# The first gather of the expert layer with the selection stationary, matmuls in TensorE's waits, and the round count on VectorE

### Which function is being tuned?

```python
def moe_ffn(x, w_router, b_router, w_gate, w_up, w_down):
    logits = (x @ w_router).astype(jnp.float32) + b_router.astype(jnp.float32)
    top_vals, top_idx = lax.top_k(logits, TOP_K)
    weights = jax.nn.softmax(top_vals, axis=-1)
    gates = jnp.sum(jax.nn.one_hot(top_idx, N_EXPERTS, dtype=jnp.float32) * weights[..., None], axis=-2)
    out = jnp.zeros_like(x)
    for e in range(N_EXPERTS):
        out = out + gates[..., e:e + 1].astype(x.dtype) * swiglu(x, w_gate[e], w_up[e], w_down[e])
    return out
# in each layer: h = h + concat(mixer, memory) @ w_out;  xn = rms_norm(h, gain);  h = h + ffn(xn)
# layer 0 has a dense ffn, layer 1 has moe_ffn; a final rms_norm ends the program
```

### Which lines change?

The first gather uses the selection as the stationary operand and the rows as 512 moving columns, into two S banks (eight matmuls); ScalarE and VectorE each copy one bank to `xfirst`, and eight transposes then fill the two T banks. `spin(n, ...)` issues n matmuls of 512 columns whose results nobody reads; 14 of them stand between the routing steps. VectorE computes the round count, which GpSimd did. GpSimd's sum of two halves and its scaling become one instruction, since ScalarE's squares are scaled now. ScalarE and VectorE split the first expert's first weight unit at other places in their order, and the lo part of the second row tile is made in two halves.

```diff
         iota = R3[:, 3072:3072 + P]
+        xfirst = R3[:, 2 * ECH:2 * ECH + D]
         sel_end = kr[:, 0].rearrange("p t s -> p (t s)")
...
+            def spin(n, bank, rows=xT[0]):
+                for _ in range(n):
+                    nc.tensor.matmul(bank[:, :], rows[:, 0:P], rows[:, 0:512], start=True, stop=True)
             rows_4()
...
             logits(1, 0)
+            spin(1, S[1])
             turn_h(1, 1)
+            spin(3, S[1])
+            logits(1, 1)
             pair, total = a_job(A_RT + 1), A[A_RT % 2][0][:, E:2 * E]
...
             nc.tensor.matmul(pair[1][:, 0:E], ones[:, :], mask[:, 0, :], start=True, stop=False)
-            nc.tensor.matmul(total, ones[:, :], mask[:, 0, :], start=True, stop=False)
-            logits(1, 1)
+            spin(5, S[1])
             pe.wait_ge(mask_done, 2)
...
                              ).then_inc(route_mm, 1)
-            nc.tensor.matmul(total, ones[:, :], mask[:, 1, :], start=False, stop=True
-                             ).then_inc(route_mm, 1)
-            def gather(tj):
-                for b in range(2):
-                    bank = t_job(tj + b)
-                    for i in range(4):
-                        d = 4 * b + i
-                        for n, (src, t) in enumerate(((xs[0], 0), (xs[1], 0), (xs[0], 1), (xs[1], 1))):
-                            if b == 0 and i == 0 and n == 3:
-                                pe.wait_ge(xs_done, NT)
-                            last = nc.tensor.matmul(bank[:, i * P:(i + 1) * P], src[:, t, d * P:(d + 1) * P],
-                                                    sel[:, t * P:(t + 1) * P], start=n == 0, stop=n == 3)
-                    last.then_inc(t_done, 1)
+            for t in range(NT):
+                last = nc.tensor.matmul(total, ones[:, :], mask[:, t, :], start=t == 0, stop=t == NT - 1)
+            last.then_inc(route_mm, 1)
+            spin(3, S[1])
+            for b in range(2):
+                bank, cols = s_job(S_GATHER + b), slice(b * 512, (b + 1) * 512)
+                for n, (src, t) in enumerate(((xs[0], 0), (xs[0], 1), (xs[1], 0), (xs[1], 1))):
+                    if b == 0 and n < 2:
+                        pe.wait_ge(xs_hi, t + 1)
+                        pe.wait_ge(sel_done, t + 1)
+                    if n == 2 and b == 0:
+                        pe.wait_ge(xs_done, 1)
+                    if n == 3:
+                        pe.wait_ge(xs_done, 2 + b)
+                    last = nc.tensor.matmul(bank[:, :], sel[:, t * P:(t + 1) * P], src[:, t, cols],
+                                            start=n == 0, stop=n == 3)
+                last.then_inc(row_mm, 1)
+            for b in range(2):
+                pe.wait_ge(s_free[(S_GATHER + b) % 2], S_GATHER // 2 + 1)
+                transposes(T_MOE + b, [xfirst[:, (4 * b + i) * P:(4 * b + i + 1) * P] for i in range(4)])
+            spin(2, A[A_RT % 2][1], wk[0])
...
-            pe.wait_ge(xs_done, 1)
-            pe.wait_ge(xs_hi, NT)
-            pe.wait_ge(sel_done, 1)
-            gather(T_MOE)
-            pe.wait_ge(sel_done, 2)
+            pe.wait_ge(sel_done, NT + 1)
             bank = s_job(S_MOE)
...
                 nc.scalar.activation(junk[:, half * 512:(half + 1) * 512], h[:, t, half * 512:(half + 1) * 512],
-                                     ACT.Square, accum_out=half_sum[:, t, half:half + 1]).then_inc(done, 1)
+                                     ACT.Square, scale=D ** -0.5, accum_out=half_sum[:, t, half:half + 1]
+                                     ).then_inc(done, 1)
...
             half_square(0, 1)
+            split(U_MOE, 0, (0,))
             rows_hi(0)
...
             router_in(1, 0)
-            split(U_MOE, 0, (0,))
+            split(U_MOE, 0, (1, 2))
             half_square(1, 1)
...
             rows_hi(1)
-            split(U_MOE, 0, (1, 2, 3))
-            act.wait_ge(rt_exp_in, 1)
-            nc.scalar.activation(r1[:, 3, :], r1[:, 2, :], ACT.Exp).then_inc(rt_exp, 1)
+            split(U_MOE, 0, (3,))
+            def first_rows():
+                act.wait_ge(row_mm, 1)
+                act_copy(xfirst[:, 0:512], S[S_GATHER % 2][:, :]).then_inc(s_free[S_GATHER % 2], 1)
...
+            first_rows()
             gathered_hi(T_MOE, 0)
             split(U_MOE + 1)
+            act.wait_ge(ahead_set, 1)
+            nc.scalar.activation(r1[:, 3, :], r1[:, 2, :], ACT.Exp).then_inc(rt_exp, 1)
             act.wait_ge(route_mm, NT)
...
-            def rows_lo(t):
+            def rows_lo(t, c0, n):
                 dve.wait_ge(xs_hi, t + 1)
-                nc.vector.scalar_tensor_tensor(xs[1][:, t, :], xn[:, t, :], rstd[:, N_FN[1], t:t + 1],
-                                               xs[0][:, t, :].bitcast(F32), ALU.mult, ALU.subtract
+                nc.vector.scalar_tensor_tensor(xs[1][:, t, c0:c0 + n], xn[:, t, c0:c0 + n], rstd[:, N_FN[1], t:t + 1],
+                                               xs[0][:, t, c0:c0 + n].bitcast(F32), ALU.mult, ALU.subtract
                                                ).then_inc(xs_done, 1)
...
             gain_tile(1, 0)
-            rows_lo(0)
-            add_tile(1, 1)
+            split(U_MOE, 0, (0,))
+            rows_lo(0, 0, D)
             dve.wait_ge(rout_in, 32)
             choose(0)
+            add_tile(1, 1)
             gain_tile(1, 1)
+            split(U_MOE, 0, (1,))
             choose(1)
+            rows_lo(1, 0, 512)
             dve.wait_ge(mask_done, NT)
...
             for t in range(NT):
-                last = nc.vector.tensor_scalar(sel[:, t * P:(t + 1) * P], iota, A[j % 2][t][:, 0:1],
-                                               mask[:, t, 0:1], ALU.is_equal, ALU.mult)
-            last.then_inc(sel_done, 1)
+                nc.vector.tensor_scalar(sel[:, t * P:(t + 1) * P], iota, A[j % 2][t][:, 0:1],
+                                        mask[:, t, 0:1], ALU.is_equal, ALU.mult).then_inc(sel_done, 1)
+            rows_lo(1, 512, 512)
             dve.wait_ge(route_mm, NT + 2)
+            step(nc.vector.tensor_reduce(r1[:, 7, 0:1], A[A_RT % 2][0][:, E:2 * E], AX.X, ALU.max))
+            step(nc.vector.tensor_scalar(r1[:, 7, 1:2], r1[:, 7, 0:1], P + 0.5, float(E), ALU.is_gt, ALU.mult))
+            nc.vector.tensor_scalar(nround[:, :], r1[:, 7, 1:2], float(E), None, ALU.add).then_inc(route_done, 1)
             for t in range(NT):
                 nc.vector.tensor_copy(ahead[:, t, :], A[j % 2][t][:, 0:E]).then_inc(a_free[j % 2], 1)
-            nc.vector.tensor_reduce(r1[:, 7, 0:1], A[A_RT % 2][0][:, E:2 * E], AX.X, ALU.max).then_inc(ahead_set, 1)
-            dve.wait_ge(ahead_set, 1)
-            nc.vector.tensor_tensor(r1[:, 2, :], top[:, :, 1], top[:, :, 0], ALU.subtract).then_inc(rt_exp_in, 1)
-            rows_lo(1)
+            dve.wait_ge(a_free[j % 2], 2 * (j // 2 + 1))
+            nc.vector.tensor_tensor(r1[:, 2, :], top[:, :, 1], top[:, :, 0], ALU.subtract).then_inc(ahead_set, 1)
+            dve.wait_ge(row_mm, 2)
+            nc.vector.tensor_copy(xfirst[:, 512:D], S[(S_GATHER + 1) % 2][:, :]
+                                  ).then_inc(s_free[(S_GATHER + 1) % 2], 1)
...
-            split(U_MOE, 0, (0,))
             gathered_lo(T_MOE, 0, (0,))
-            split(U_MOE, 0, (1, 2))
+            split(U_MOE, 0, (2,))
             gathered_lo(T_MOE, 0, (1,))
...
                 pool.wait_ge(ssum_done, 2 * n + t + 1)
-                step(nc.gpsimd.tensor_tensor(ssum[:, n, t:t + 1], half_sum[:, t, 0:1], half_sum[:, t, 1:2], ALU.add))
-                inverse_rms(rstd[:, n, t:t + 1], ssum[:, n, t:t + 1], D, rstd_done if t else rstd_0, 1)
+                step(nc.gpsimd.tensor_scalar(rstd[:, n, t:t + 1], half_sum[:, t, 0:1], half_sum[:, t, 1:2], EPS,
+                                             ALU.add, ALU.add))
+                nc.gpsimd.tensor_tensor(rstd[:, n, t:t + 1], rstd[:, n, t:t + 1], mhalf[:, 0:1], ALU.pow
+                                        ).then_inc(rstd_done if t else rstd_0, 1)
             nc.gpsimd.iota(iota, pattern=[[1, P]], base=0, channel_multiplier=0,
...
             pool.wait_ge(ahead_set, 1)
-            step(nc.gpsimd.tensor_scalar(r1[:, 7, 1:2], r1[:, 7, 0:1], P + 0.5, float(E), ALU.is_gt, ALU.mult))
-            nc.gpsimd.tensor_scalar(nround[:, :], r1[:, 7, 1:2], float(E), None, ALU.add).then_inc(route_done, 1)
             step(nc.gpsimd.tensor_scalar(slot_of[:, :, :], ahead[:, :, :], 1e4, None, ALU.add))
```

More of the change, by code:

```diff
@@ L201, in build @@
     S_LAT = 8
-    S_MOE = 14
+    S_GATHER = 14
+    S_MOE = 16
     slots = nc.dram_tensor("slots", (BLOCKS, P, D), F32, kind="Internal").ap()
@@ L330, in build @@
         c_ready = sem("c_ready")
-        rt_exp_in, rt_exp = sem("rt_exp_in"), sem("rt_exp")
+        rt_exp = sem("rt_exp")
         mask_done, route_done = sem("mask_done"), sem("route_done")
@@ L337, in build @@
         router_set, ahead_set = sem("router_set"), sem("ahead_set")
+        row_mm = sem("row_mm")
```

### What did one profiled run look like?

How to read it: one execution, slowest core, us unless ns; L and a number is a source line. 1 busy time by engine, 2 the same in 40 slices (tenths; PEclk the granted TensorE clock), 3 DMA queues, 4 the chain that set the end, 5 groups by cost and what they waited for, 6 DMA issues and landing times.

```text
span 1023.0 us, 15063 instructions
## 1 busy us (share of the span) xinstructions
PE 997.1 (97%) x5324; PEld 895.9 (88%) x5324; DVE 756.8 (74%) x900; ACT 652.8 (64%) x869; POOL 53.9 (5%) x89
## 2 busy tenths in 40 slices
PE   7999999999999999999999999999999999999996
PEld 6987879989998899988889898998989889898984
DVE  4657665557456566666569989898998989989898
ACT  4655344344344445554568787878878787887973
POOL 1301000000000100000170000000000000000010
PEclk9999999999999999999979999999999999999999
DMA  9753597868655557333559999999999999999992
GB/s 320 217 165 124 185 315 245 259 215 287 212 168 208 194 162 197 98 128 120 199 176 414 410 394 384 348 419 351 401 375 364 410 342 414 354 387 383 360 417 105
DMA packets 120409, 287.14 MB, mean 281 GB/s; under 512 B 11569, under 2 KB 55617, under 8 KB 120370
## 3 DMA queue, kind: packets, MB, share of 16 engines
q1 hardware_dynamic: 117762, 277.63, 75.5%
q0 software_dynamic: 2608, 8.98, 2.5%
HBM read 269.81 MB, written 16.78 MB: 280 GB/s over the span
## 4 chain that ended last, share of the span: by engine, by line
PE 84%; DVE 8%; ACT 3%; DMA 2%; issue 2%; POOL 1%; SPq 0%; POOLq 0%; DVEq 0%; ACTq 0%
PE A L513 21%; PE A L515 21%; PE A L514 21%; PE S L515 4%; PE S L514 4%; PE S L513 4%; DVE lo L1419 3%; PE T L558 2%; DMA raw<-in_moe_w_down 1%; PE T L957 1%; ACT hi L1017 1%; DMA raw<-in_gm_w_in 1%; PE T L593 1%; PE T L898 1%; PE T L909 1%
## 5 line engine op out<-in xcount | busy, mean ns | idle before, releaser
L1419 DVE TENSOR_TENSOR lo<-raw,hi 128x896 fp32r<-128x896 f32 (+4 forms) x518 | 568.9, 1157 | 118.2 <-ACT hi L1017 117.4
L1017 ACT ACTIVATE hi<-raw 128x896 fp32r<-128x896 f32 (+4 forms) x518 | 483.6, 1003 | 139.3 <-PE A L515 119.4
L513 PE MATMUL A<-lo,xT_hi 128*128 128x448 f32 (+2 forms) x964 | 351.0, 364 | 2.4 <-DVE xT_lo L1450 2.4
L515 PE MATMUL A<-hi,xT_hi 128*128 128x448 f32 (+2 forms) x964 | 347.0, 360 | 0.0
L514 PE MATMUL A<-hi,xT_lo 128*128 128x448 f32 (+2 forms) x964 | 346.8, 360 | 0.0
L513 PEld LDWEIGHTS A<-lo,xT_hi 128*128 128x128 f32 x964 | 181.8, 189 | 18.4 <-DVE xT_lo L1450 3.0
L515 PEld LDWEIGHTS A<-hi,xT_hi 128*128 128x128 f32 x964 | 181.6, 188 | 16.2
L514 PEld LDWEIGHTS A<-hi,xT_lo 128*128 128x128 f32 x964 | 181.8, 189 | 14.9
L513 PE MATMUL S<-lo,xT_hi 128*128 128x512 f32 x224 | 88.5, 395 | 0.0
L515 PE MATMUL S<-hi,xT_hi 128*128 128x512 f32 x224 | 87.5, 391 | 0.0
L514 PE MATMUL S<-hi,xT_lo 128*128 128x512 f32 x224 | 87.4, 390 | 0.0
(11 more groups left out here) (224 smaller groups left out, 873.5 us busy)
## 6 DMA issues: line engine op xcount, KB each, us to landing
raw<-in_moe_w_gate SPq DMA_DIRECT2D x64, 896.0 KB, 6.8
raw<-in_moe_w_up SPq DMA_DIRECT2D x64, 896.0 KB, 7.8
raw<-in_moe_w_down SPq DMA_DIRECT2D x64, 896.0 KB, 7.6
raw<-in_ff_w_gate SPq DMA_DIRECT2D x8, 1408.0 KB, 6.8
raw<-in_ff_w_up SPq DMA_DIRECT2D x8, 1408.0 KB, 6.7
raw<-in_gm_w_in SPq DMA_DIRECT2D x10, 1024.0 KB, 5.3
slots<-sel SPq DMA_DIRECT2D x18, 512.0 KB, 7.9
raw<-in_w_mem_kv SPq DMA_DIRECT2D x8, 1024.0 KB, 6.3
```

The source lines that it names most:

```text
L513: nc.tensor.matmul(out, stat[0], mov[1], start=start, stop=False)
L515: return nc.tensor.matmul(out, stat[0], mov[0], start=False, stop=stop)
L1017: return nc.scalar.activation(out, in_, ACT.Copy)
L1419: nc.vector.tensor_tensor(piece(lo, SPLIT, u, i), piece(raw, RAW, u, i), piece(hi, SPLIT, u, i).bitcast(F32), ALU.subtract).then_inc(lo_do ...
```

### How fast was the old version?

| what | before |
|---|---|
| median of 3 runs (lowest to highest) | 1024.52 us (1024.03 to 1024.64) |
| profiled execution: its own time | 1024.8 us |
| profiled execution: span of the trace | 1023.0 us |
| mean granted TensorE clock | 0.989 |
| busy share of the span: TensorE matmul, VectorE, ScalarE, GpSimd | 97%, 74%, 64%, 5% |
| share of TensorE in the chain that ended last | 84% |
| TensorE's waits from 523 us to the end | 2.0 us for a lo part and 0.2 us for h, both after the experts |

### Faster or slower?

New time over old: 0.9982, so close to no change.

| what | before | after |
|---|---|---|
| median of 20 runs each | 1024.58 us | 1023.21 us |
| lowest run | 1023.76 us | 1020.48 us |
| ratio, with its 95% interval | | 0.9982 [0.9976, 0.9988] |
| profiled execution: own time, span | 1024.8, 1023.0 us | 1023.63, 1021.9 us |
| its mean granted clock | 0.989 | 0.991 |

The kernel became faster by 0.18%, 1.8 us (1.2 to 2.5), where 5 us were forecast. The ratio is that of the mean times, without one run of the kernel before that took 2546.82 us; the medians are 1.4 us apart. The changed kernel's runs are spread from 1020.5 to 1024.2 us, so the profiled execution stands for the slower half of them.

A forecast was written before the change was run, and what follows sets the result against it. TensorE was taken to set the end, through when its first expert matmul starts and at what clock. Earlier start 4.2, full clock 1.8, less 1.0 given back, made 5 us: 1019.4 us, range 1017.0 to 1022.6.

The forecast's parts named there:

- The path: Before the expert loop: GpSimd's end selection, which TensorE turns first, sets the start; it finishes near 518.3 us instead of 520.27.
- The start: At the first expert matmul: it starts near 518.9 us, 4.2 us earlier.
- The clock: At the start of the experts: at full clock, ten matmuls of 0.37 us each take half, 1.8 us more gained.
- The 1 us that goes back: Before the third weight unit's split: VectorE waits for GpSimd's row numbers, which gives back about 1 us of the gain.
- The rest of the experts: In the expert loop: the weights restart about 5 us earlier too, so most of the gain should last.
- The sum: Whole kernel: 4.2 from the start plus 1.8 from the clock minus 1.0 given back, 5 us faster.
- The way to a slower end: Routing: clock falls anyway, spins cost about 0.43 us each before ready matmuls, GpSimd ends later: 1027 us; slower 0.06.

### Why was the prediction wrong?

The main cause of the measured outcome: the change brings the experts forward by 2.3 us, but TensorE then waits 1.41 us for GpSimd's end selection right ahead of them, the clock falls to half as that wait ends, and 14 expert matmuls run 0.37 us apart instead of 0.20. With seven more filler matmuls in that wait, and nothing else changed, the clock stayed at full speed and the kernel took 1020.38 us, 0.9958 of the kernel before, instead of 1023.21 us and 0.9982: by the ratios 2.5 us were lost there. Not every run of the changed kernel loses as much: the six with a mean granted clock of 0.996 took 1020.5 to 1022.4 us, the other fourteen, at 0.989 to 0.995, took 1022.1 to 1024.2.

Step by step:

- **The path.** It was said that GpSimd's end selection would set the start and come near 518.3 us. It came at 518.43 us, and TensorE waited for it: the path was right. That the time was hit is partly luck. GpSimd's chain took 3.65 us from its first step, where 3.1 were forecast, because its last pair of comparisons took 1.85 us instead of 1.20; and the traced execution ran 0.63 us ahead of the one before from a point well ahead of the change.
- **The start** was forecast 4.2 us earlier. It was 2.95 us earlier by the timelines (519.78 and 522.73 us), and 2.3 without that lead. Besides GpSimd's longer chain, 1.30 us lie between the start of the end selection's transposes and that of the first expert matmul, where 0.30 us were in the kernel before. The profile names a lo part from VectorE as the releaser, but of VectorE's results the first expert matmul needs only a weight part made from 508.35 us on and rows that were ready at 516.95. The gap was 1.0 to 1.3 us in every traced run with those transposes ahead of the loop and the wide gather. In the kernel before the selection was long ready. The entry into the loop, issued only after that wait, is a reading that fits; it was not tried alone.
- **The clock.** That at full clock the ten slow matmuls would take half, 1.8 us more, is the step that failed. It took for granted that spins that hold the clock through the routing also hold it to the experts. The trace has them end 1.4 us too early, and 14 matmuls are slow instead of 10: 0.7 us lost instead of 1.8 us gained.
- **The 1 us that goes back** because VectorE waits for GpSimd's row numbers before it splits the third weight unit. VectorE did wait, 1.94 us, but TensorE has no wait there in the trace, and none either with the wait filled, where the experts ran at full clock from the start and VectorE waited the same 1.94 us. With all filler matmuls taken out TensorE did wait 0.57 us for that unit, but there VectorE had waited 0.19 us for the row numbers and 1.91 us for ScalarE's hi part. So the term didn't show, and the one wait that looks like it has another cause.
- **The rest of the experts.** That the weights would restart earlier and the gain last was right: the last expert matmul was 2.18 us earlier, as the start and four more slow matmuls make it (2.95 - 0.7).
- **The tail** was not in the sum. In the profiled execution a second fall of the clock, ahead of the scatter, goes with another 1.0 us. With ten matmuls added to fill that wait, and the clock held at 1.00 there, the kernel took 1022.95 us (ratio 0.9984), no difference that these runs resolve, so the median's shortfall is not shown to lie there.
- **The sum** of these, in the two profiled executions: of the 5 us forecast, 1.9 are missing at the start and 2.5 at the clock, 1.0 was not given back, 1.0 was lost in the tail, and 0.6 is the lead: 5 - 1.9 - 2.5 + 1.0 - 1.0 + 0.6 = 1.2 us, which is what 1024.8 and 1023.63 us differ by.
- **Which part pays.** The sum gave the spins the earlier routing and the later full clock. Taking them out altogether cost nothing: 1022.01 us, ratio 0.9974 against 0.9982 with overlapping intervals. The wide gather pays: with the narrow one back and no spins it was 1023.82 us, 1.8 us more. So without spins the gather does what they were credited with: it is short, and it brings the clock back just ahead of the experts. The narrow gather with the spins was not tried.
- **The way to a slower end** that was named, the clock falling all the same and the spins standing in front of ready work, did occur in one traced execution, of the kernel with the end selection's transposes moved behind the experts: the clock fell near 507.4 us, and the run took 1024.30 us, not 1027.

The Trainium skill, page "TensorE: Matmul & The Clock Gate", section "HAM oscillation — how this bites in real kernels", tells a mechanism of this kind: a wait between groups of matmuls lets the clock fall, and the next group starts slow. The trace agrees as to the order of events: 1.00 up to the wait of 1.41 us, then 0.59 and 0.50. The waits in that section's example are of about 3 to 5 us; here the fall followed one of 1.41 us, and the measurement decides. The same page of the Trainium skill, in Part 1 under "What's actually happening", says that the number of slow matmuls changes from run to run of one kernel. The runs here bear that out in times (1020.48 to 1024.22 us for one kernel), and two traces with the same code up to the gather had the clock fall near 507.4 us in one, where TensorE shows as busy throughout, and near 518.5 us in the other.

### What carries over to other kernels?

In this kernel filler matmuls were worth their place only right up to the work whose speed sets the end: 14 of them bought nothing that could be measured, seven more in the last wait bought 2.5 us. So look for the last wait before that work, and fill that one first. When a stage is shortened, ask which engine now comes last (here GpSimd, by 1.4 us) and what TensorE's clock does while it waits. Useful work can do the filler's job: here the gather in its wide form was shorter, and the clock was back at 1.00 behind it.

### What did the runs show of the hardware?

- The two gathers left the clock in different states, in one traced execution each of the kernel without spins. With 32 matmuls of 128 columns, which began at half clock near 514.8 us, TensorE shows as busy for 3.00 us of every 3 and the clock was still 0.50 in the window from 521 us; with eight matmuls of 512 columns, which began at half clock near 514.0 us, it was 1.00 in the window from 518 us.
- GpSimd's steps took longer where VectorE worked beside them. The same pair of 128 x 128 comparisons took 1.20 us in the kernel before, where none of VectorE's weight subtractions ran beside it, 1.85 us in the changed one, where one of them did (1.08 us), and 2.99 us with the round count back on GpSimd, where they ran beside it for some 2.4 us. A 128 x 1 step, the first of the round count, took 0.97 us in the kernel before, while VectorE made a lo part, and 0.26 us where VectorE was idle beside it. The Trainium skill, page "Trainium Architecture — The Big Picture", section "What this means for kernel authors", says that VectorE and GpSimd share a port pair under an exclusive lock. These durations agree with that; no run here isolates it.
